# Edge columns of an FFN conv in one step for all chunks, and a norm's weight and bias behind the position mixing

**Trace summary.** One profiled execution on the slowest core, in us unless ns is written; L12 is line 12 of the kernel. 1 busy time (PEld: TensorE's weight loads), 2 busy tenths in 40 slices (PEclk: granted clock), 3 DMA queues, 4 the chain that ended last, 5 costly groups with the idle time before them and its releaser, 6 DMA issues.

```text
span 1972.6 us, 24402 instructions; the slowest of 8 cores (1917.7 to 1972.6 us)
## 1 busy us (share of the span) xinstructions
PE 1698.1 (86%) x7940; PEld 762.7 (39%) x7940; DVE 1097.6 (56%) x2220; ACT 919.6 (47%) x1437; POOL 494.8 (25%) x414
## 2 busy tenths in 40 slices
PE   1466588899789989999898998899899997989996
PEld 1423244344344433344343443444333443434432
DVE  3233386645854475623767367644856338554782
ACT  4331265435743275332854356543844247532761
POOL 2010165211512043210522024210522014130460
PEclk8788799899899998788998998899987889989998
DMA  9853598946640453213631336314531236313532
GB/s 207 204 128 64 86 149 158 180 116 178 213 150 25 156 188 123 86 64 129 206 128 71 107 123 200 125 64 151 192 121 67 81 117 214 128 44 134 176 139 86
DMA packets 104749, 260.35 MB, mean 132 GB/s; under 512 B 50352, under 2 KB 63536, under 8 KB 80304
## 3 DMA queue, kind: packets, MB, share of 16 engines
q1 hardware_dynamic: 46896, 235.21, 35.0%
q0 software_dynamic: 57728, 23.60, 11.2%
HBM read 241.48 MB, written 40.89 MB: 143 GB/s over the span
## 4 chain that ended last, share of the span: by engine, by line
PE 57%; DVE 20%; ACT 11%; issue 6%; POOL 2%; DMA 2%; DVEq 1%; another core or an unknown queue 0%; ACTq 0%; POOLq 0%
PE ps L158 57%; DVE acc L134 8%; ACT mx L128 3%; ACT acc L128 3%; DVE y L134 2%; DVE vt L131 2%; DMA ring<-w_in 2%; ACT L128 2%; DVE vlnz L131 1%; DVE bst L149 1%; POOL acc L131 1%; DVE vt L134 1%; ACT vt L128 1%; ACT bb L128 1%; DVE cu L134 1%
## 5 line engine op out<-in xcount | busy, mean ns | idle before, releaser
L158 PE MATMUL ps<-y,ring 128*128 128x512 bf16 (+1 forms) x3680 | 839.0, 390 | 92.5 <-DVE uh L140 28.9
L158 PEld LDWEIGHTS ps<-y,ring 128*128 128x128 bf16 x3680 | 365.9, 102 | 554.0 <-issue 203.8
L131 POOL TENSOR_TENSOR acc<-acc,bb 128x511 f32<-128x511 f32 x176 | 223.4, 1270 | 1186.0 <-DVE uh L140 1083.5
L134 DVE SCALAR_TENSOR_TENSOR acc<-ps,vecs_s,acc 128x510 f32<-128x510 f32 x528 | 395.2, 748 | 58.8 <-ACT bb L128 6.5
L128 ACT ACTIVATE acc<-ps,vecs_s 128x512 f32<-128x512 f32 x352 | 273.7, 777 | 219.5 <-PE ps L158 184.1
L158 PE MATMUL ps<-g,ring 128*128 128x512 bf16 x1408 | 326.4, 394 | 3.7 <-DVE acc L134 3.7
L158 PE MATMUL ps<-a,diag 128*128 128x512 bf16 (+1 forms) x1116 | 250.8, 391 | 5.2 <-DVE acc L134 5.2
L131 POOL TENSOR_TENSOR g<-acc 128x512 bf16<-128x512 f32 x176 | 223.8, 1271 | 1.9 <-DVE acc L131 1.4
L128 ACT ACT_TABLE_LOAD x104 | 133.4, 1283 | 173.7 <-PE ps L158 68.2
L158 PEld LDWEIGHTS ps<-g,ring 128*128 128x128 bf16 x1408 | 141.9, 101 | 183.7 <-issue 57.9
L128 ACT ACTIVATE mx<-xb 128x512 bf16<-128x512 f32 (+1 forms) x208 | 106.2, 592 | 169.9 <-PE ps L158 137.9
(11 more groups left out here) (56 smaller groups left out, 794.0 us busy)
## 6 DMA issues: line engine op xcount, KB each, us to landing
ring<-scr SPq DMA_DIRECT2D x167, 1024.0 KB, 4.9
scr<-ring SPq DMA_DIRECT2D x23, 1024.0 KB, 9.6
xb<-xT SPq DMA_DIRECT2D x12, 1024.0 KB, 5.7
ring<-w_up POOLq DMA_DIRECT2D x44, 256.0 KB, 8.0
outT<-cu SPq DMA_DIRECT2D x32, 256.0 KB, 13.3
outT<-vt SPq DMA_DIRECT2D x32, 256.0 KB, 13.3
xb<-xT SPq DMA_DIRECT2D x2, 2048.0 KB, 17.7
ring<-w_in POOLq DMA_DIRECT2D x4, 1024.0 KB, 36.4
```

Source lines behind the costliest of these rows:

```text
L131: return lambda e: e.tensor_tensor(**kw)
L134: return lambda e: e.scalar_tensor_tensor(**kw)
L158: last = e.matmul(o, l, r, start=st, stop=sp)
```

**Timings so far.**

| | us |
|---|---|
| median of the 3 runs shown | 1941.26 |
| lowest and highest of them | 1923.92 and 2045.93 |
| profiled execution, slowest core (core 3), first to last instruction | 1972.6 |
| the same execution, fastest core (core 4) | 1917.7 |
| TensorE busy on core 3 | 1698.1 (86%) |
| VectorE, ScalarE, GpSimd busy on core 3 | 1097.6, 919.6, 494.8 |

**Task.**

```python
y   = rms_norm(h, mix_norm_g)
z   = y @ w_in + b_in                      # conv value | conv gate | gMLP u | gMLP v, 512 each
# group A: GLU, causal depthwise conv of width 31, layer norm, swish
# group B, in blocks of 128 positions, 8 heads of 64 channels:
v   = layer_norm(gelu(b_v), ln_g, ln_b)
sp  = einsum("hts,bnshd->bnthd", w_s * tril, v) + b_s
B   = gelu(b_u) * sp
h   = h + concat[A, B] @ w_out
y2  = rms_norm(h, ffn_norm_g)
up  = causal_dwconv(y2 @ w_up)             # width 3 over positions, 2 x 2816 channels, plus bias
h   = h + (silu(up[..., :2816]) * up[..., 2816:]) @ w_down
out = rms_norm(h, final_norm_g)
```

**Modification.** There are two parts. In FFN-up, `acc` and `g` are now computed for columns 2 to 511 only. VectorE copies the first two and the last two raw columns of each chunk from PSUM into `hist`, which keeps them for all tiles. After the last pair of a tile a new step `s_edge` computes columns 0 and 1 of all 22 gate and 22 value chunks at once: three taps, the bias, silu and the product into `g[:, :, 0:2]`. `s_corr`, the additions to each chunk, `uh`, `corr` and `ctmp` go. Every down unit now also waits for the name `gedge`. The last tile, which saved no history before, makes the copies too.

In the gMLP group `s_vln` is one operation per block, written as bf16. The mixing's two heads write the lower and the upper 64 partitions of a bank, so the zeros are gone (and the clear of `vlnz`). The norm's weight, now one value per partition, and a combined bias (`bsp`: the norm's bias through the mixing matrix, plus the position bias) are applied in one operation for four blocks behind it. `bsp` is built once by `build_bsp`, after the halo's first projection and ahead of `build_diag`; the bias is split in two bf16 parts for it.

```diff
+        def build_bsp():
+            P.op("dve", _CP(out=lbb[0], in_=lbv), reads=[("vt", 2)], writes=[("vln", 0)])
+            P.op("dve", _TT(out=lbb[1], in0=lbv, in1=lbb[0], op=ALU.subtract),
+                 reads=[("vt", 2), ("vln", 0)], writes=[("vln", 1)])
+            b = next_bank()
...
+            P.op("pe", _MM(lst), reads=[("vln", 0), ("vln", 1)] + [("wsm", h) for h in range(8)], writes=[PS(b)])
+            P.op("dve", _TT(out=bsp[:], in0=psb[b][:].rearrange("p (c t) -> p c t", c=4), in1=bs, op=ALU.add),
+                 reads=[PS(b), ("vt", 3)], writes=["bsp"])
...
-                    P.op("dve", _TS(out=vt[:, sidx, :], in0=vt[:, sidx, :], scalar1=bag[:, sidx, 0:1],
+                    P.op("dve", _TS(out=vln[:, sidx, :], in0=vt[:, sidx, :], scalar1=bag[:, sidx, 0:1],
                                     scalar2=rsb[:, sidx:sidx + 1], op0=ALU.subtract, op1=ALU.mult),
...
-                    P.op("dve", _TT(out=vt[:, sidx, :], in0=vt[:, sidx, :], in1=tiles[:, 1, :], op=ALU.mult),
-                         reads=[("vt", sidx), "tiles"], writes=[("vt", sidx)])
-                    for hh in range(2):
-                        P.op("dve", _TT(out=vlnz[:, sidx, :, hh, hh * 64:(hh + 1) * 64],
...
                     for sidx in range(nsub):
-                        lst.append((psb[b][:, sidx * 128:(sidx + 1) * 128], vlnz[:, sidx, ch, 0, :], wsm[:, 2 * ch, :], True, False))
-                        lst.append((psb[b][:, sidx * 128:(sidx + 1) * 128], vlnz[:, sidx, ch, 1, :], wsm[:, 2 * ch + 1, :], False, True))
+                        for hh in range(2):
+                            c0 = ch * 128 + hh * 64
+                            lst.append((psb[b][64 * hh:64 * hh + 64, sidx * 128:(sidx + 1) * 128], vln[:, sidx, c0:c0 + 64],
+                                        wsm[:, 2 * ch + hh, :], True, True))
...
-                    for sidx in range(nsub):
-                        P.op("dve", _TT(out=st_t[:, sidx * 128:(sidx + 1) * 128], in0=psb[b][:, sidx * 128:(sidx + 1) * 128],
-                                        in1=bs[:, ch, :], op=ALU.add),
+                    P.op("dve", _STT(out=st_t[:, 0:T].rearrange("p (s t) -> p s t", t=128),
+                                     in0=psb[b][:, 0:T].rearrange("p (s t) -> p s t", t=128), scalar=vcol(C_LBG + ch),
+                                     in1=bsp[:, ch, :].unsqueeze(1).to_broadcast([128, nsub, 128]),
+                                     op0=ALU.mult, op1=ALU.add),
...
-                        if not last_tile:
-                            P.op("dve", _CP(out=uh[nxt][:, jj, v, :], in_=psb[pb][:, T - 2:T]),
...
+                        P.op("dve", _CP(out=hist[:, jj, v, h0 + 2:h0 + 6].rearrange("p (a b) -> p a b", b=2),
+                                        in_=ends(psb[pb])),
+                             reads=[PS(pb)] + after_act, writes=[("hist", ti, jj, v)])
...
-                        else:
-                            P.op("dve", _TT(out=ab[:, 0:2], in0=ab[:, 0:2], in1=corr[:, jj, v, :], op=ALU.add),
-                                 reads=["corr", K], writes=[K])
...
+            def s_edge():
...
+                P.op("dve", _TT(out=ed[0][:], in0=hs(0), in1=wv(0), op=ALU.mult), reads=hk + ["vecs"], writes=["ed0"])
+                for tap in (1, 2):
+                    P.op("dve", _TT(out=ed[1][:], in0=hs(tap), in1=wv(tap), op=ALU.mult), reads=hk + ["vecs"], writes=["ed1"])
+                    P.op("dve", _TT(out=ed[0][:], in0=ed[0][:], in1=ed[1][:], op=ALU.add), reads=["ed0", "ed1"], writes=["ed0"])
+                P.op("dve", _TT(out=ed[0][:], in0=ed[0][:], in1=bv, op=ALU.add), reads=["ed0", "vecs"], writes=["ed0"])
+                P.op("act", _ACT(out=ed[1][:, :, 0, :], in_=ed[0][:, :, 0, :], func=AF.Silu), reads=["ed0"], writes=["ed1"])
+                P.op("dve", _TT(out=g[:, :, 0:2], in0=ed[1][:, :, 0, :], in1=ed[0][:, :, 1, :], op=ALU.mult),
+                     reads=["ed0", "ed1"], writes=["gedge"])
...
                 def f():
-                    if j == 0 and not first:
-                        s_corr()
                     f0()
                     f1()
+                    if j == 10:
+                        s_edge()
...
-                    P.op("pe", _MM(lst), reads=[("g", f0 + c) for c in range(n)] + [("ring", slot)], writes=wr)
+                    P.op("pe", _MM(lst), reads=[("g", f0 + c) for c in range(n)] + ["gedge", ("ring", slot)], writes=wr)
```

More of the change, by code:

```diff
@@ L38 @@
 C_CAW = 226
-C_EPSR = C_CAW + 124
+C_LBG = C_CAW + 124
+C_EPSR = C_LBG + 4
 C_EPSL = C_EPSR + 1
@@ L208, in build_nc @@
         vt = sb("vt", [128, 4, 512], F32)
-        vlnz = sb("vlnz", [128, 4, 4, 2, 128], BF16)
+        vln = sb("vln", [128, 4, 512], BF16)
+        lbb = [vln[:, i, :] for i in range(2)]
+        lbv = vt[:, 2, :]
+        bs = vt[:, 3, :].rearrange("p (c t) -> p c t", c=4)
         wsT = vt[:, 0:2, :].rearrange("p a (b c) -> p (a b) c", c=128)
@@ L254, in build_nc @@
         vcol = lambda c: vecs[:, c:c + 1]
[L256 to L259, removed]
+        P.op("sp", _DMA([(vecs[:], vecs_d), (tiles[:], tiles_d[:, 0, :]), (lbv, tiles_d[:, 1, :]), (wsT, wsT_d), (maskT[:], mask_d),
+                         (bs, bs_d), (ident[:], ident_d)]),
+             writes=["vecs", "tiles", "maskT", "ident"] + [("vt", i) for i in range(4)], sem="cst", inc=16 * 7)
         P.op("pool", _MS(a[:], 0.0), writes=[("a", c) for c in range(4)])
@@ L414, in s_invv @@
                          reads=yk + [("ring", slot)], writes=[PS(b)])
-                    P.op("dve", _TT(out=vt[:, sidx, :], in0=psb[b][:, 0:512], in1=tiles[:, 0, :], op=ALU.add),
+                    P.op("dve", _TT(out=vt[:, sidx, :], in0=psb[b][:, 0:512], in1=tiles[:], op=ALU.add),
                          reads=[PS(b), "tiles"], writes=[("vt", sidx)])
@@ L598, in s_pair, with ends @@
                 return f
-            def s_corr():
-                w0v = vecs[:, C_CFW:C_CFW + 44].rearrange("p (v j) -> p j v", v=2)
-                w1v = vecs[:, C_CFW + 44:C_CFW + 88].rearrange("p (v j) -> p j v", v=2)
-                uk = [("uh", cur, jj, v) for jj in range(NFC) for v in range(2)]
-                P.op("dve", _TT(out=corr[:, :, :, 0], in0=uh[cur][:, :, :, 0], in1=w0v, op=ALU.mult),
-                     reads=uk + ["vecs"], writes=["corr"])
-                P.op("dve", _TT(out=ctmp[:], in0=uh[cur][:, :, :, 1], in1=w1v, op=ALU.mult),
-                     reads=uk + ["vecs"], writes=["ctmp"])
-                P.op("dve", _TT(out=corr[:, :, :, 0], in0=corr[:, :, :, 0], in1=ctmp[:], op=ALU.add),
-                     reads=["corr", "ctmp"], writes=["corr"])
-                P.op("dve", _TT(out=corr[:, :, :, 1], in0=uh[cur][:, :, :, 1], in1=w0v, op=ALU.mult),
-                     reads=uk + ["vecs", "corr"], writes=["corr"])
+            def ends(p):
+                return p[:, 0:T].rearrange("p (a b) -> p a b", b=2)[:, 0:T // 2:T // 2 - 1, :]
```

71 lines of the change are left out of this document (35 added, 36 removed).

**Forecast.** TensorE was taken as the bound, stopped by VectorE's queue. Start 2, start-up 7.5, first tile 18, tiles 2 to 7 90.6, last tile -5 make 113 us: 1941.3 - 113 = 1828; range 1791 to 1855, with rivals to 1888.

**After the run.** Run time went down by 6.7%.

The changed kernel takes 1801.24 us (median of 4 runs, lowest 1797.71); the kernel before, run beside it, 1933.97. The ratio is 0.9333, with a 95% interval from 0.9289 to 0.9377: some 129 us less, where 113 were predicted, from a start 11 us too high (1941.3).

A forecast was written before the change was run, and what follows sets the result against it.

The forecast's parts named there:

- The bound and the cause: TensorE bounds the kernel, VectorE's queue stops it; VectorE is late because each pair's small add waits for GpSimd's multiply.
- First place: FFN-up to in-projection: without the small adds VectorE's pairs are shorter and the in-projection starts 4.8 us earlier per tile.
- Second place: Position mixing: with weight and bias behind it, five stalls and the slow matmuls behind them go, 10.3 us a tile.
- The first tile: Tile 1: 8 us from taking out columns 0 and 1, 10 from moving weight and bias behind the mixing; 18 us.
- Start-up with start: Ahead of tile 1's FFN: five blocks of 1.54 us saved, 7.5 us, plus 2 us for the removed GpSimd clear.
- The edge step: After pair 21: lands 9.6 us later, covered by two convs in tiles 1 to 7, a loss of 5 in tile 8.
- the 14 to 17 us feared for it: Edge operations after pair 21: if each waited for a whole GpSimd multiply, up to 3.8 us in seven tiles, 27 us.
- (a): Rival: ScalarE keeps the pace before statistics and in-projection, so nothing is gained there; 1865 us, chance 0.2.
- (b): Rival: a denser TensorE gets more stretches at a lower granted clock on all cores, 55 us; 1883 us, chance 0.08.
- (c): Rival: the mixing's 280 products on 64 partitions don't overlap and cost 56 us; 1884 us, chance 0.04.
- (d): Rival: the edge operations end late in every tile, over 13.4 us after pair 21, holding TensorE; slower, chance 0.03.
- The four places of stall: TensorE's stalls in a steady tile: FFN-up 1.84, statistics 4.29, in-projection 4.44, mixing 7.3 us; given as 19 us together.

The follow-up runs named there:

- the run with the split edge step: The changed kernel with the last tile's edge step in three parts, after FFN-up units 4, 8 and 10: 1784.99 to 1789.45 us, ratio 0.9225.
- the FFN half alone: Only the new columns 0 and 1 (edge operations and history) put into the kernel before, gMLP norm as before: 1866.17 us, ratio 0.968.
- the gMLP half alone: Only the norm's weight and bias behind the mixing and half-wide products put into the kernel before, FFN conv as before: 1867.10 us, ratio 0.9687.

**Why the prediction was right, and where its terms were off.**

*The bound and the cause hold.* The small add waits for GpSimd because of its second SBUF input: shown from both sides, by giving it one (33 us gained) and by putting such adds back (68 lost).

*First place: 4.8 us predicted, 7.6 measured* (start of the tile to in-projection, 67.65 to 60.06). Two sizes were off. VectorE's pair in arrears was put at 3.1 us with 0.1 between all operations; three gaps are that long, but each copy starts 0.09 before the tap ahead of it ends, and the pair takes 2.69. Over the five pairs of the forecast that is 2 of the 2.8 us. So the arrears are worked off faster, and the squares come earlier: the statistics wait 1.63 where 3 was said. And the in-projection waits 4.38 where 3 was said. Where TensorE waited for the statistics' inputs, in both kernels, the in-projection starts a nearly fixed time after the statistics end: 11.3 us after (1087.69, which is 1085.80 + 1.89, to 1098.97), 11.6 before (958.06, which is 954.76 + 3.30, to 969.68). Pending evacuations, a table load, Ln, Exp and the eight scalings of 5.4 us lie between, and one unit of 6.9 us covers them. An earlier start of the chain didn't shorten this stall; a second unit in between did, and so does a wait for weights ahead of the statistics, which gives the chain time (in the run with the split edge step 3.31 us for weights, and the in-projection waits 2.52). The two errors in the stalls had opposite signs, so that the forecast came nearer than its terms is in part luck.

*Second place: 10.3 predicted, 9.4 measured* (7.7 from the in-projection to the first conv, 1.7 in that conv). Not all stalls went, 0.82 and 0.72 stayed. Of the 7.3 us, 4.4 are still there with the FFN half alone (2.84 and two of 0.76) and 2.7 with the gMLP half alone, so the norm's operations were the larger part, as said.

*The first tile* gained 20.4 for 18. *Start-up with start* gained 7.8 for 9.5. The five blocks brought their part: on core 4 TensorE's waits for them fell from 7.02 to 5.36 us in the halo and from 15.45 to 8.79 in tile 1, 8.3 together for 7.5. The 2 us for the clear that went came to nothing. This step failed: the clear was taken as time on the path, and the order of x and weights in the DMA engines takes it back.

*The edge step* lands 8.9 us after pair 21 in the last tile, where 9.6 was worked out; the last tile lost 6.1 for 5. The edge operations, core 4 (least/middle/longest ns), and their end in the last tile, from the timelines of GpSimd and VectorE:

```profile
L132 DVE TENSOR_TENSOR ed<-hist,vecs_s x24: 250/1054/1310, 370.3 to 1729.7; 128x88 f32<-128x88 f32 x24
```

```profile
1726.64 2.49 POOL L132 TENSOR_TENSOR g<-acc 128x510 bf16<-128x510 f32 x2
1726.97 2.27 DVE L132 TENSOR_TENSOR ed<-hist,vecs_s 128x88 f32<-128x88 f32 x2
```

TensorE ends pair 21 at 1722.67. The first two operations (two SBUF inputs) take 2.27 us together and end at 1729.24, GpSimd at 1729.13, which is the 6.5 us of the sum; behind that each takes 0.25 (250 ns is also the least of the 24 above; the 16 that read `ed` twice take 249 to 251 ns). Only four of the six come after GpSimd's end, 1.4 us where the sum had 2 for six. So the rule of the Trainium skill, "SBUF — State Buffer", section "Who interferes with whom", does hold for the first two of them, and this run's trace agrees with it; but GpSimd has only two multiplies left when they begin, so the delay is paid once and not six times, and the 14 to 17 us feared for it didn't come. In steady tiles the two convs cover the step, as said.

*The rivals.* (a) ScalarE's part of the chain does stay, in the 11.3 us, but it doesn't take the gain of the first place. (b) The clock didn't take anything back: all eight cores have a mean granted clock of 0.956 to 0.962 after, where core 4, the highest before, had 0.938. This rival's 55 us were read from one execution of the kernel before, and in six others its cores lie within 14 us, so they were no measure of what a denser TensorE costs. A stretch of core 4 before and then after (length, busy time of the engines with counts, PEclk, DMA share, GB/s):

```profile
462.00:1120.00 658.00, 594.09 (x2671) 267.48 (x2725) 395.26 (x786) 329.13 (x489) 164.97 (x132) 0.96 0.39 132
```

```profile
462.00:1120.00 658.00, 621.98 (x2878) 280.26 (x2935) 355.79 (x657) 362.08 (x547) 190.01 (x152) 0.99 0.44 149
```

TensorE is busier and its clock is nearer to full, and fewer stalls have a slow stretch behind them: the eight statistics matmuls take 1.89 us behind a stall of 1.63 where they took 3.30 behind one of 4.29. (c) Half-wide products are not dear but cheap; by shape, core 4 (busy us, mean ns):

```profile
L159 PE MATMUL ps<-wsm,vln 128*64 128x128 bf16 x280 | 12.3, 234 | 19.1 <-DVE vln L138 14.2 <-DVE hist L141 4.9
```

12.3 us of TensorE's time for all of them, where it was 28.6 (some of that behind stalls, at 1.01 us for eight). The mean record of one is 234 ns long, but eight take 0.41 us together, so they overlap. (d) No stall stands ahead of the down-projection in any steady tile that was read.

*The base.* 11 of the 27 us between 1828 and 1801 come from 1941.3 as the start, a median of only three runs from 1923.92 to 2045.93; 1801.24 / 0.9333 is 1930. The other 16 are the terms: tiles 2 to 7 14.3, tile 1 2.4, less 1.7 and 1.1, which makes 13.9 on core 4; the last 2 lie between core 4 and the slowest core.

Two numbers of the forecast don't follow from its own terms. The four places of stall listed add up to 17.9 us, not 19; what is missing is one of 1.06 us in front of the next unit of FFN-up, which went too. And the low end of the range, with 10 us at the first place and 12 at the second, comes to 1787, not 1791. Neither changes the sum.

What stays open: the small waits of 0.82 and 0.72 at the mixing weren't taken apart, nor why the start with the FFN half alone is 2.9 us later than before.

**What to carry to other kernels.**

Where an engine's loop is longer than its operations add up to, look for the operation whose end meets another engine's end: here two columns of work cost 0.6 us of a 3.85 us loop, because of where their inputs lay. Read inputs from PSUM where that is possible, or collect the small operations in one step, and then look at what waits for that step where nothing covers it, the last tile. The stall behind a dependent chain didn't shrink here when the chain started earlier, only with more work in its cover; that work in turn laid bare a wait for weights that a later stall had absorbed, 16 us on the slowest core. And a load that waits for its buffer holds up everything queued behind it.

**What the runs showed of the hardware that was not expected.**

- Records of VectorE overlap in part: the tap of 1070.11 has 0.75 us, and the copy behind it starts 0.66 after it, at 1070.77. Behind a copy there is a gap of 0.1 (1070.01 to 1070.11). So a pair whose five records sum to 2.55 us takes 2.69 (the 1.60 in its rows spans two taps of 0.75 and the gap between them).
- A VectorE add of two columns with both inputs in SBUF takes 160 ns, or up to 1019 and then ends with GpSimd's multiply; with one input in PSUM none of 308 took over 163. Of six such operations of 88 columns only the first two were held (2.27 us together), because GpSimd had two multiplies left.
- Eight products with 64 output partitions take 0.41 us, eight with 128 took 0.61 at the same place; no gap shows at the switch between the two shapes: the full-wide matmuls ahead, from 1134.96 for 13.98 us, end at 1148.94, and the first half-wide one starts at 1148.87.
- The DMA engines of a core went from a share of 0.01 to 1.01 and 358 GB/s within 20 us, because the first load in SyncE's queue waited for its buffer and the loads behind it with it.
